# Differential attention: weights split into f16 pieces in row layout and turned by one DMA transpose per unit

## The chip, the cores and the metric

One Trainium2 chip (trn2), one core. The metric is device time in microseconds of one execution of the whole program, a median over runs. One profiled execution is shown beside it.

## The reference, cut to what matters

The program is one layer of a hybrid encoder trunk over 1024 tokens of width 1024: one input projection, four branches, a gated merge of the branches, cross attention over 256 memory tokens, a mixture of experts, and a final norm. The change lies in branch C, differential attention with 4 heads. Each head has two softmax maps over all 1024 keys; their difference multiplies the values:

```
s    = einsum('bhmqd,bhmkd->bhmqk', q_blk, kt) + bias
p    = softmax(s, axis=-1)
attn = p[:, :, 0] - lam * p[:, :, 1]
o    = einsum('bhqk,bhkd->bhqd', attn, vt)
...
o    = rmsnorm(o, norm_g) * (1.0 - lambda_init)
```

The bias is minus a slope times the distance of query and key. A merge adds, for each branch, sigmoid(h W_gate + b) times (branch W_up).

## The kernel before, in words

Matrix products in 16-bit floats are made exact enough by pieces: an operand is split into a high f16 piece and the f16 rest, and three products (high-high, high-low, low-high) are summed. Weights come from HBM in chunks of two 128-row blocks by 256 columns (256 KB) into four landing slots. ScalarE casts a chunk to its high piece (line 1356) and either VectorE (line 1942) or, for the panels named in `by_pool` (`merge01` to `merge03` and `nq` among them), GpSimd makes the low piece in two instructions (lines 2741 and 2743).

`plan_schedule` writes one list of steps, and each engine's program walks this one list and emits its own part of each step. So the order of the list is the order on every engine. `dense` cuts the matmuls of a list of weight panels into parts of six (line 787) and puts a part wherever the list `between` holds a `None`. Where a step needs another engine, it waits on a counter's mark (`wait_ge(*counter(...).at(...))`).

Differential attention is cut into NH x TT = 32 units, u = 8 h + qt: one head and one block of 128 queries. It is woven into the dense work of `merge(0)`: four panels, 16 "gate" groups of four parts each and 16 "up" groups of one part. A "gate" group's bank is evacuated by ScalarE's tanh (line 1377), an "up" group's by VectorE (line 1966), after which GpSimd adds it to the sum (line 2750). The first unit's scores are made in the dense stage ahead. The steps of a unit are these:

- `diff_qk` (lines 892 to 906 and 2254 to 2274): TensorE makes the scores of both maps m, two matmuls of 512 columns each (line 904), into banks 2 to 5. VectorE scales, adds the bias, writes the result to `DS[u % 2][:, m, :]` and takes the extreme of each row into `d_mx` (line 2271).
- `diff_exp` (line 1634): ScalarE's exp in place, once for each map, with the row sums into `d_l`.
- `diff_comb` (lines 2281 to 2286): VectorE takes the reciprocals of the sums, works out the factor of map 1, and adds map 1 times the factor to map 0 in place. It waits for the copy of the output of unit u-2 (`o`).
- `diff_tr` (lines 907 to 918, 1637 to 1644, 2288 to 2295): TensorE turns the eight 128x128 blocks of the combined f32 weights (line 917), four into bank 6 and four into bank 7; ScalarE copies each bank, times 16, to the high f16 piece (line 1643), and VectorE makes the low piece from the bank (line 2294). Both land in `DAT[u % 2]`.
- `diff_pv` (lines 919 to 930 and 1645 to 1651): TensorE multiplies with the values, 24 matmuls of 64 columns (line 928), into bank 6; ScalarE copies the result, times the reciprocal of the sum, to `DO` (line 1650).

For heads 2 and 3 a step `diff_stack` has SP copy keys and queries within the arena with 16 DMAs of 64 KB (lines 1272 and 1273).

The order around one unit u is written by hand: scores of u+1; `diff_tr` of u; exp of u+1; a part of matmuls; for some u the stacking; a part; comb of u+1; `diff_pv` of u; after each second unit one more part. So two units hold five parts.

SP issues each weight chunk at its `conv` step, after a wait that the chunk four earlier has been split (`lo_of`, line 1255). After the stage come `("fin", "diff")`, which norms the branch's output, and the GDN branch.

Of the kernel before, what the change touches and what calls it, by code (L numbers as in the profile page):

```python
# [24 lines left out]
P = 128  # L25
T = 1024
# [155 lines left out]
def plan_schedule(panels):  # L182
# [121 lines left out]
def build(nc, A, out, known):  # L304
# [15 lines left out]
    with ExitStack() as ctx:  # L320
# [67 lines left out]
        def scol(n):  # L388
# [55 lines left out]
        DAT = [(f16(BR + 16128 + 1024 * s, TT, P), f16(BR + 16640 + 1024 * s, TT, P)) for s in range(2)]  # L444
# [4 lines left out]
        d_mx = [scol(2) for _ in range(2)]  # L449
        d_l = [scol(2) for _ in range(2)]  # L450
# [47 lines left out]
            "diff": dict(o=DO, gate=None, tmp=DTMP, row=R_DIFFN, scale=0.8 / PSCALE, times=PSCALE, y=0),  # L498
# [119 lines left out]
        N_STACK = 16  # L618
        pe_mm = counter("pe_mm")
# [5 lines left out]
        def lo_of(c):  # L625
            return (pool_lo if c in pool_chunks else vec_lo).at(c)
# [129 lines left out]
        def _(pe):  # L756
            for step in schedule:
# [149 lines left out]
                elif what == "diff_tr":  # L907
                    u, r = step[1:]
                    q, v, a = counter("pe_diff"), counter("vec_diff"), counter("act_diff")
                    if r == 0:  # L910
                        pe.wait_ge(*v.at("comb", u))
                        if u:
                            pe.wait_ge(*a.at("o", u - 1))
                    elif u:
                        pe.wait_ge(*v.at("at", u - 1, 1))
                    for k in range(4):
                        tr = nc.tensor.transpose(PS[:, 6 + r, k * P:k * P + P], DS[u % 2][:, 0, (4 * r + k) * P:(4 * r + k + 1) * P], ident)  # L917
                    tr.then_inc(*q.mark("tr", u, r))
                elif what == "diff_pv":
# [317 lines left out]

        @block.sync
        def _(sp):
            for step in schedule:  # L1240
# [9 lines left out]
                elif step[0] == "conv":  # L1250
                    i, j = step[1:]
                    c = chunk0[i] + j
                    k = 2 * j
                    if c >= NLAND:
                        sp.wait_ge(*lo_of(c - NLAND))
                    for src, k0, c0 in panels[i]["parts"]:
                        if k0 <= k < k0 + src.shape[1]:
                            sp.dma_start(LAND[c % NLAND][:, :, c0:c0 + src.shape[2]], src[:, k - k0:k - k0 + 2, :])\
                                .then_inc(land[c % NLAND], 16)
# [85 lines left out]
        def _(act):  # L1345
            S = nc.scalar
            for step in schedule:
# [10 lines left out]
                elif what == "evac":  # L1358
# [48 lines left out]
                    elif name != "up":  # L1407
# [15 lines left out]
                        if g == 0:  # L1423
# [7 lines left out]
                            elif name == "nq":  # L1431
                                act.wait_ge(*counter("pe_diff").at("tr", NH * TT - 1, 1))
# [193 lines left out]
                elif what == "diff_exp":  # L1626
# [5 lines left out]
                    for m in range(2):  # L1632
                        act.wait_ge(*v.at("max", u, m))
                        S.activation(DS[u % 2][:, m, :], DS[u % 2][:, m, :], ACT.Exp, scale=-1.0,  # L1634
                                     bias=d_mx[u % 2][:, m:m + 1], accum_out=d_l[u % 2][:, m:m + 1])\
                            .then_inc(*a.mark("p", u, m))
                elif what == "diff_tr":
                    u, r = step[1:]
                    a, q = counter("act_diff"), counter("pe_diff")
                    act.wait_ge(*q.at("tr", u, r))  # L1640
                    if u >= 2:
                        act.wait_ge(*q.at("o", u - 2))
                    S.activation(DAT[u % 2][0][:, 4 * r:4 * r + 4, :], PS[:, 6 + r, :].rearrange("p (k n) -> p k n", k=4), ACT.Copy,  # L1643
                                 scale=PSCALE).then_inc(*a.mark("at", u, r))
                elif what == "diff_pv":
# [4 lines left out]
                    S.activation(DO[:, qt, h * 64:h * 64 + 64], PS[:, 6, 0:64], ACT.Copy, scale=d_rl[u % 2][:, 0:1])\  # L1650
# [258 lines left out]
        def _(dve):  # L1909
# [23 lines left out]
            for step in schedule:  # L1933
# [320 lines left out]
                elif what == "diff_qk":  # L2254
# [11 lines left out]
                    for m in range(2):  # L2266
                        dve.wait_ge(*q.at("s", u, m))
                        if u >= 2 and m == 0:
                            dve.wait_ge(*q.at("tr", u - 2, 1))
                            dve.wait_ge(*v.at("comb", u - 2))  # L2270
# [3 lines left out]
                            .then_inc(*v.mark("max", u, m))  # L2274
                elif what == "diff_comb":
# [12 lines left out]
                elif what == "diff_tr":  # L2288
                    u, r = step[1:]
                    v, a, q = counter("vec_diff"), counter("act_diff"), counter("pe_diff")  # L2290
                    dve.wait_ge(*a.at("at", u, r))
                    if u >= 2:
                        dve.wait_ge(*q.at("o", u - 2))
                    V.scalar_tensor_tensor(DAT[u % 2][1][:, 4 * r:4 * r + 4, :], PS[:, 6 + r, :].rearrange("p (k n) -> p k n", k=4),
# [655 lines left out]
```

## Time and profile before

| what | value |
|---|---|
| median of 3 runs | 2077.36 us |
| lowest and highest run | 2075.2 and 2079.83 us |
| profiled execution, span from first to last instruction | 2082.2 us |
| TensorE busy share of the span | 93% |
| VectorE, ScalarE, GpSimd | 67%, 52%, 16% |

Of the profiled execution only its span is given, which is its own time as far as the profile tells it. A busy share is the union of an engine's instructions over the span; it averages over stages with different limits. In rows of the trace, PE is TensorE's matmuls, PEld its weight loads, DVE VectorE, ACT ScalarE, POOL GpSimd, SPq DMA issues of SyncE.

### The profile page before, as it was taken

The page shows a single profiled execution, that of the slowest core. Times are in us where ns is not written, and L with a number is a line of the kernel's source. Part 1 is how long each engine was busy: PE and PEld are TensorE (multiplying, and loading weights), DVE is VectorE, ACT ScalarE, POOL GpSimd, SP SyncE. Part 2 cuts the span into 40 slices and gives each one's busy share as a digit, 9 for nine tenths or more (in the row PEclk, how much of TensorE's full clock was granted, in tenths as well). Part 3 has the DMA queues.
Part 4 walks back from the last instruction along what each step waited for, and adds up shares of the span by engine and source line. Part 5 has one row for each costly group of instructions (what it writes and reads, how often), then busy time and mean ns, then how long its engine had stood idle before and what let it go on. Part 6 is the DMA issues. An engine that isn't in the chain of part 4 may idle for free.

```text
span 2082.2 us, 32477 instructions
## 1 busy us (share of the span) xinstructions
PE 1934.1 (93%) x12820; PEld 1168.6 (56%) x12820; DVE 1398.2 (67%) x1799; ACT 1084.5 (52%) x1582; POOL 325.0 (16%) x292
## 2 busy tenths in 40 slices
PE   6999999999999999999999999896799999999991
PEld 3464565555544547787578855586355444444440
DVE  4545523899856687544452845436799999999996
ACT  4572323666656432212342534434488888888862
POOL 6000200444300513331000000000101111111103
PEclk9999999999999999999999999998799999999995
DMA  5411112211011442321521420413699999999976
GB/s 192 152 51 43 29 41 62 62 49 53 21 41 46 152 161 68 102 71 58 196 71 52 131 72 21 160 37 133 244 414 422 422 422 422 422 423 422 422 298 263
DMA packets 140520, 360.42 MB, mean 173 GB/s; under 512 B 38224, under 2 KB 91632, under 8 KB 113776
## 3 DMA queue, kind: packets, MB, share of 16 engines
q1 hardware_dynamic: 96608, 279.57, 35.5%
q10 hardware_dynamic: 34944, 46.14, 6.4%
q0 software_dynamic: 8848, 33.03, 4.1%
q8 instruction: 85, 1.39, 0.3%
q14 instruction: 35, 0.29, 0.0%
HBM read 307.85 MB, written 46.66 MB: 170 GB/s over the span
## 4 chain that ended last, share of the span: by engine, by line
PE 80%; DVE 8%; ACT 5%; issue 4%; DMA 1%; ACTq 1%; SPq 1%; DVEq 0%; POOL 0%; POOLq 0%
PE psum L787 40%; PE psum L1192 24%; ACT arena L1634 2%; PE psum L1181 1%; PE psum L1091 1%; PE psum L1116 1%; DVE arena L2286 1%; PE psum L1038 1%; PE psum L917 1%; PE psum L1023 1%; PE psum L804 1%; PE psum L1210 1%; PE psum L1032 1%; PE psum L989 1%; DVE arena L2386 1%
## 5 line engine op out<-in xcount | busy, mean ns | idle before, releaser
L787 PE MATMUL psum<-arena 128*128 128x512 f16 (+2 forms) x6000 | 1014.5, 326 | 7.2 <-DVE arena L2081 2.8
L787 PEld LDWEIGHTS psum<-arena 128*128 128x128 f16 x6000 | 569.7, 98 | 389.4 <-issue 22.1
L1192 PE MATMUL psum<-arena 128*128 128x512 f16 x2304 | 514.1, 382 | 15.4 <-issue 12.4
L744 DVE SCALAR_TENSOR_TENSOR arena<-arena 128x2048 f16<-128x2048 f32 x192 | 437.5, 2286 | 58.3 <-ACT arena L738 58.2
L738 ACT ACTIVATE arena<-arena 128x2048 f16<-128x2048 f32 x192 | 365.5, 1908 | 69.4 <-DMA arena<-in_w_dram 42.3
L1192 PEld LDWEIGHTS psum<-arena 128*128 128x128 f16 x2304 | 225.0, 99 | 282.5 <-issue 25.5
L1942 DVE SCALAR_TENSOR_TENSOR arena<-arena 128x512 f16<-128x512 f32 (+1 forms) x185 | 125.1, 695 | 123.9 <-ACT arena L1356 123.3
L2853 POOL DMA_INDIRECT arena<-xhat,arena x32 | 67.4, 2105 | 840.8 <-PE psum L1181 446.2
L1356 ACT ACTIVATE arena<-arena 128x512 f16<-128x512 f32 (+1 forms) x212 | 127.3, 616 | 40.7 <-DMA arena<-in_mix_out_dram 6.9
L1377 ACT ACTIVATE arena<-psum,arena 128x512 f32<-128x512 f32 x64 | 43.8, 685 | 153.9 <-PE psum L787 148.4
L1441 ACT ACTIVATE arena<-psum 128x512 f32<-128x512 f32 (+3 forms) x51 | 29.9, 585 | 119.3 <-PE psum L787 119.3
L1405 ACT ACTIVATE arena<-arena 128x256 f32<-128x256 f32 x64 | 26.7, 416 | 107.6 <-DVE arena L1978 106.6
L2741 POOL TENSOR_SCALAR arena<-arena 128x512 f32<-128x512 f32 x27 | 57.2, 2118 | 136.5 <-ACT arena L1356 136.5
L2271 DVE CUSTOM_DVE_ANT_0 arena<-psum,arena 128x1024 f32<-128x1024 f32 x64 | 75.6, 1219 | 1.7 <-PE psum L904 1.6
L1966 DVE SCALAR_TENSOR_TENSOR arena<-arena,psum 128x512 f32<-128x512 f32 x64 | 43.8, 684 | 49.1 <-PE psum L787 34.9
L1634 ACT ACTIVATE arena<-arena 128x1024 f32<-128x1024 f32 x64 | 72.9, 1147 | 6.8 <-DVE arena L2271 6.6
L1978 DVE SCALAR_TENSOR_TENSOR arena<-psum,arena 128x512 f32<-128x512 f32 x32 | 22.1, 690 | 63.0 <-PE psum L787 62.9
L1996 DVE SCALAR_TENSOR_TENSOR arena<-psum,arena 128x512 f16<-128x512 f32 x36 | 24.8, 689 | 58.0 <-ACT arena L1441 31.0
L1643 ACT ACTIVATE arena<-psum 128x512 f16<-128x512 f32 x64 | 34.7, 595 | 55.1 <-PE psum L917 34.3
L2813 POOL TENSOR_TENSOR arena<-arena 128x512 f32<-128x512 f32 x32 | 34.6, 1101 | 145.2 <-DMA arena<-gdn_inv 105.7
L1857 ACT ACTIVATE arena<-psum 128x512 f32<-128x512 f32 x64 | 38.2, 597 | 14.2 <-PE psum L1192 13.8
L1181 PE MATMUL psum<-arena 128*128 128x128 f32 x256 | 34.5, 279 | 10.0 <-DMA arena<-xhat,arena 10.0
(392 smaller groups left out, 2160.7 us busy)
## 6 DMA issues: line engine op xcount, KB each, us to landing
arena<-in_w_dram SPq DMA_DIRECT2D x192, 1024.0 KB, 11.9
arena<-in_merge_w_dram SPq DMA_DIRECT2D x64, 256.0 KB, 3.1
yrows<-arena ACTq DMA_DIRECT2D x32, 512.0 KB, 7.9
arena<-in_w_in_dram SPq DMA_DIRECT2D x48, 256.0 KB, 2.8
gdn_lq<-arena ACTq DMA_DIRECT2D x8, 1024.0 KB, 4.0
arena<-gdn_lq ACTq DMA_DIRECT2D x8, 1024.0 KB, 5.0
arena<-in_xattn_wkv_dram SPq DMA_DIRECT2D x32, 256.0 KB, 3.0
yrows<-arena POOLq DMA_DIRECT2D x1, 7680.0 KB, 24.1
```

The lines of the kernel that those rows point to most:

```text
L738: nc.scalar.activation(half_of(pieces(e, m)[0], half), half_of(XLAND[m], half), ACT.Copy, scale=WS).then_inc(w_hi[m], 1)
L744: nc.vector.scalar_tensor_tensor(half_of(lo, half), half_of(XLAND[m], half), WS, half_of(hi, half), ALU.mult, ALU.subtract).then_inc(w_lo[ ...
L787: mm = nc.tensor.matmul(bank[prt[0]:prt[1], c0:c1], lhs[a](k), rhs[b](k), start=(k == 0 and a + b == 0), stop=(k == nk - 1 and a == 1))
L1181: tr = nc.tensor.transpose(PS[:, k // 4, (k % 4) * P:(k % 4) * P + P], xs[:, k, :], ident)
L1192: mm = nc.tensor.matmul(PS[:, bank, :], left[a][:, k, :], right[b][:, k, columns], start=k + a + b == 0, stop=(k == n - 1 and a == 1))
L1356: S.activation(W[i % 2][0][:, 2 * j:2 * j + 2, 0:wide], LAND[c % NLAND][:, :, 0:wide], ACT.Copy, scale=WS).then_inc(*act_hi.mark(c))
L1377: S.activation(SG[gate_no[n] % 2], bank, ACT.Tanh, scale=0.5 / WS, bias=half_b[:, 8 * kind[1] + kind[2]:8 * kind[1] + kind[2] + 1]).then_i ...
L1634: S.activation(DS[u % 2][:, m, :], DS[u % 2][:, m, :], ACT.Exp, scale=-1.0, bias=d_mx[u % 2][:, m:m + 1], accum_out=d_l[u % 2][:, m:m + 1])\
L1942: V.scalar_tensor_tensor(W[i % 2][1][:, 2 * j:2 * j + 2, 0:wide], LAND[c % NLAND][:, :, 0:wide], WS, W[i % 2][0][:, 2 * j:2 * j + 2, 0:wid ...
L2271: V.tensor_tensor_reduce(out=DS[u % 2][:, m, :], in0=PS[:, 2 + 2 * m:4 + 2 * m, :].rearrange("p a b -> p (a b)"), in1=DWH[:, 896 - P * qt: ...
L2741: G.tensor_scalar(landed_c, landed_c, WS, None, ALU.mult).then_inc(*counter("pool_w_scaled").mark(chunk))
L2853: G.indirect_dma_start(XR[e % 2], None, XH_D, bass.IndirectOffsetOnAxis(IDX[:, e:e + 1], 0)).then_inc(rows_in[e % 2], 16)
```

## The change

Three things change. First, the combined weights of a unit are split into f16 pieces while they still lie in rows (queries in partitions): ScalarE casts to the high piece, GpSimd subtracts to get the low piece. Both go side by side, 128 x 2048 f16, into `DHL`, which occupies the memory of `DS[u % 2][:, 1, :]`. One DMA transpose, issued by SP, turns both into `DAT`. TensorE's transposes, and ScalarE's and VectorE's work on their banks, are gone. Second, the products with the values of unit u-1 come after the exp of u+1, one unit later, and alternate between banks 6 and 7. Third, the factor 16 enters as log 16 in the bias of the first map's exp, by a small instruction on VectorE (`top`), and SP issues weight chunks up to four ahead for the panels from `merge01` until `nq`.

```diff
-        diff += [("diff_qk", u + 1)] * more + [("diff_tr", u, 0), ("diff_tr", u, 1)] + [("diff_exp", u + 1)] * more + [None]
+        diff += [("diff_qk", u + 1)] * more + [("diff_turn", u)] + [("diff_exp", u + 1)] * more + [None]
+        diff += [("diff_pv", u - 1)] * (u > 0)
         if u % TT == 1 and 2 <= u // TT + 1 < NH:
             diff += [("diff_stack", u // TT + 1)]
-        diff += [None] + [("diff_comb", u + 1)] * more + [("diff_pv", u)] + [None] * (u % 2)
+        diff += [None] + [("diff_comb", u + 1)] * more + [None] * (u % 2)
+    diff += [("diff_pv", NH * TT - 1)]
...
+        DHL = [f16(BR + 12032 + 2048 * s + 1024, 2 * T) for s in range(2)]
+        DAT = [f16(BR + 16128 + 1024 * s, 2 * TT, P) for s in range(2)]
...
 TensorE, diff_pv
-                    pe.wait_ge(*v.at("at", u, 1))
+                    pe.wait_ge(turned[u % 2], 16 * (u // 2) + 16)
+                    if u >= 2:
+                        pe.wait_ge(*a.at("o", u - 2))
...
-                            mm = nc.tensor.matmul(PS[:, 6, 0:64], DAT[u % 2][x][:, k, :], DVT[y][:, k, h * 64:h * 64 + 64],
+                            mm = nc.tensor.matmul(PS[:, 6 + u % 2, 0:64], DAT[u % 2][:, x * TT + k, :], DVT[y][:, k, h * 64:h * 64 + 64],
...
 SP, conv
+                    here = chunk0[step[1]] + step[2]
+                    until = here + NLAND if first_ahead <= here < last_ahead else here
+                    for c in range(loaded, until + 1):
...
+                    loaded = max(loaded, until + 1)
+                elif step[0] == "diff_turn":
+                    u = step[1]
+                    sp.wait_ge(*counter("pool_diff").at("lo", u))
+                    if u >= 2:
+                        sp.wait_ge(*counter("pe_diff").at("o", u - 2))
+                    sp.dma_start_transpose(DAT[u % 2], DHL[u % 2]).then_inc(turned[u % 2], 16)
...
 ScalarE
-                        act.wait_ge(*v.at("max", u, m))
+                        act.wait_ge(*(v.at("max", u, 1) if m else v.at("top", u)))
...
+                elif what == "diff_turn":
+                    u = step[1]
+                    a, v = counter("act_diff"), counter("vec_diff")
+                    act.wait_ge(*v.at("comb", u))
+                    S.activation(DHL[u % 2][:, 0:T], DS[u % 2][:, 0, :], ACT.Copy).then_inc(*a.mark("hi", u))
...
 VectorE, diff_qk
                         if u >= 2 and m == 0:
-                            dve.wait_ge(*q.at("tr", u - 2, 1))
-                            dve.wait_ge(*v.at("comb", u - 2))
+                            dve.wait_ge(*counter("pool_diff").at("lo", u - 2))
+                        elif u >= 2:
+                            dve.wait_ge(turned[u % 2], 16 * (u // 2))
...
+                        if m == 0:
+                            dve.wait_ge(*v.at("max", u, 0))
+                            V.tensor_scalar(d_top[u % 2], d_mx[u % 2][:, 0:1], math.log(PSCALE), None, ALU.add).then_inc(*v.mark("top", u))
...
 GpSimd
+                elif what == "diff_turn":
+                    u = step[1]
+                    pool.wait_ge(*counter("act_diff").at("hi", u))
+                    G.tensor_tensor(DHL[u % 2][:, T:2 * T], DS[u % 2][:, 0, :], DHL[u % 2][:, 0:T], ALU.subtract)\
+                        .then_inc(*counter("pool_diff").mark("lo", u))
```

## Rows read from the trace of the kernel before

**Rows 1.** The page's first line: the span.

```profile
span 2082.2 us, 32477 instructions
```

**Rows 2.** Busy time by stretches, whole stage: length, then busy us (instructions) of each engine.

```profile
core 0: us, PE busy (x) PEld busy (x) DVE busy (x) ACT busy (x) POOL busy (x), PEclk, DMA share, GB/s
...
365.00:575.00 210.00, 197.51 (x1711) 114.82 (x1710) 181.69 (x310) 137.65 (x262) 85.26 (x54) 1.00 0.17 46
```

**Rows 3.** The chain of waits over two units: start us, us, what.

```profile
442.18 1.30 DVE arena L2286
443.52 1.09 PE psum L917 x8
...
449.22 1.37 issue
...
454.42 1.29 DVE arena L2286
```

**Rows 4.** Instructions in order of time, one unit and the next: start us, us, instruction.

```profile
444.52 1.22 DVE L2271 CUSTOM_DVE_ANT_0 arena<-psum,arena 128x1024 f32<-128x1024 f32 x1
...
446.32 1.15 ACT L1634 ACTIVATE arena<-arena 128x1024 f32<-128x1024 f32 x1
...
447.59 0.17 DVE L2281 RECIPROCAL arena<-arena 128x2 f32<-128x2 f32 x1 [0.64 <-ACT arena L1634]
...
447.79 0.22 DVE L2283 SCALAR_TENSOR_TENSOR arena<-arena 128x1 f32<-128x1 f32 x1
...
448.04 1.28 DVE L2286 SCALAR_TENSOR_TENSOR arena<-arena 128x1024 f32<-128x1024 f32 x1
...
449.30 0.69 DVE L1966 SCALAR_TENSOR_TENSOR arena<-arena,psum 128x512 f32<-128x512 f32 x1
```

**Rows 5.** Groups of instructions, the first five from 380 to 570 us: busy, mean ns | idle before.

```profile
L2741 POOL TENSOR_SCALAR arena<-arena 128x512 f32<-128x512 f32 x19 | 44.3, 2334 | 125.4 <-ACT arena L1356 125.4
...
L2294 DVE SCALAR_TENSOR_TENSOR arena<-psum,arena 128x512 f16<-128x512 f32 x61 | 39.2, 683 | 1.4 <-ACT arena L1643 1.4
L1643 ACT ACTIVATE arena<-psum 128x512 f16<-128x512 f32 x62 | 33.6, 595 | 54.4 <-PE psum L917 33.6 <-issue 20.8
...
L2743 POOL TENSOR_TENSOR arena<-arena 128x512 f16<-128x512 f32 x19 | 22.0, 1159 | 1.6
L2750 POOL TENSOR_TENSOR arena<-arena 128x512 f32<-128x512 f32 x15 | 19.1, 1274 | 31.0 <-DVE arena L1966 31.0
...
L1789 ACT ACTIVATE arena<-arena 128x1024 f16<-128x1024 f32 (+1 forms) x9 | 8.5, 954 | 6.4 <-DVE arena L1972 6.4
```

**Rows 6.** DMA issues of the whole trace: KB each, median us to landing.

```profile
arena<-arena SPq DMA_DIRECT2D x64, 64.0 KB, 2.0
...
xhat<-arena SPq DMA_DIRECT2D x8, 512.0 KB, 3.1
...
arena<-gdn_inv ACTq DMA_DIRECT2D x16, 128.0 KB, 5.2
...
gdn_diag<-arena ACTq DMA_DIRECT2D x2, 512.0 KB, 6.5
arena<-gdn_diag ACTq DMA_DIRECT2D x2, 512.0 KB, 5.7
```

**Rows 7.** SP's issues in order of time, first and last of 16 stacking DMAs.

```profile
462.33 0.51 SPq L1272 DMA_DIRECT2D arena<-arena  x1
...
472.42 0.59 SPq L1273 DMA_DIRECT2D arena<-arena  x1
```

**Rows 8.** TensorE in order of time, and busy time by stretches of 1 us.

```profile
1427.00 1.09 PE L1130 MATMUL psum<-arena 128*128 128x128 f32 x8 [2.66 <-DVE arena L1978]
...
1430.00:1431.00 1.00, 1.00 (x6) 0.75 (x5) 0.04 (x1) 0.00 (x0) 0.00 (x0) 0.50 0.00 0
...
1432.00:1433.00 1.00, 1.00 (x25) 0.99 (x24) 0.00 (x0) 0.28 (x1) 0.00 (x0) 0.98 0.07 16
```

**Rows 9.** Instructions in order of time at the end of the stage.

```profile
568.18 1.09 PE L917 MATMUL psum<-arena 128*128 128x128 f32 x8 [1.34 <-DVE arena L2286]
...
571.70 0.86 PE L928 MATMUL psum<-arena 128*128 128x64 f16 x24
```

More of the change, by code:

```diff
@@ L443, in build @@
         DS = [f32(BR + 12032 + 2048 * s, 2, T) for s in range(2)]
-        DAT = [(f16(BR + 16128 + 1024 * s, TT, P), f16(BR + 16640 + 1024 * s, TT, P)) for s in range(2)]
+        DHL = [f16(BR + 12032 + 2048 * s + 1024, 2 * T) for s in range(2)]
+        DAT = [f16(BR + 16128 + 1024 * s, 2 * TT, P) for s in range(2)]
         QSTACK = (f16(BR + 8192, 2, T), f16(BR + 18176, 2, T))
@@ L449, in build @@
         d_mx = [scol(2) for _ in range(2)]
+        d_top = [scol(1) for _ in range(2)]
         d_l = [scol(2) for _ in range(2)]
@@ L497, in build @@
             "gla": dict(o=GO, gate=GOGT, tmp=GTMP, row=R_GLAN, scale=1.0, times=1.0, y=1),
-            "diff": dict(o=DO, gate=None, tmp=DTMP, row=R_DIFFN, scale=0.8 / PSCALE, times=PSCALE, y=0),
+            "diff": dict(o=DO, gate=None, tmp=DTMP, row=R_DIFFN, scale=0.8, times=1.0, y=0),
             "gdn": dict(o=NO, gate=NZT, tmp=NTMP, row=R_GDNN, scale=1.0, times=1.0, y=1),
@@ L618, in build @@
         N_STACK = 16
+        turned = [sem(f"diff_turned{s}") for s in range(2)]
         pe_mm = counter("pe_mm")
@@ L906, in _ @@
                         mm.then_inc(*q.mark("s", u, m))
[L907 to L918, printed above, removed]
                 elif what == "diff_pv":
@@ L1236, in _ @@
             beyond(pe, block_beyond)
+        owner = [i for i, p in enumerate(panels) for _ in range(p["nk"] // 2)]
+        first_ahead, last_ahead = (chunk0[[p["name"] for p in panels].index(n)] for n in ("merge01", "nq"))
         @block.sync
         def _(sp):
+            loaded = 0
             for step in schedule:
@@ L1250, in _ @@
                 elif step[0] == "conv":
[L1251 to L1259, printed above, removed]
+                    here = chunk0[step[1]] + step[2]
+                    until = here + NLAND if first_ahead <= here < last_ahead else here
+                    for c in range(loaded, until + 1):
+                        i = owner[c]
+                        k = 2 * (c - chunk0[i])
+                        if c >= NLAND:
+                            sp.wait_ge(*lo_of(c - NLAND))
+                        for src, k0, c0 in panels[i]["parts"]:
+                            if k0 <= k < k0 + src.shape[1]:
+                                sp.dma_start(LAND[c % NLAND][:, :, c0:c0 + src.shape[2]], src[:, k - k0:k - k0 + 2, :])\
+                                    .then_inc(land[c % NLAND], 16)
+                    loaded = max(loaded, until + 1)
[5 more added lines that the diff above has]
+                    sp.dma_start_transpose(DAT[u % 2], DHL[u % 2]).then_inc(turned[u % 2], 16)
                 elif step[0] == "diff_stack":
@@ L1632, in _ @@
                     for m in range(2):
-                        act.wait_ge(*v.at("max", u, m))
+                        act.wait_ge(*(v.at("max", u, 1) if m else v.at("top", u)))
                         S.activation(DS[u % 2][:, m, :], DS[u % 2][:, m, :], ACT.Exp, scale=-1.0,
-                                     bias=d_mx[u % 2][:, m:m + 1], accum_out=d_l[u % 2][:, m:m + 1])\
+                                     bias=d_mx[u % 2][:, 1:2] if m else d_top[u % 2], accum_out=d_l[u % 2][:, m:m + 1])\
                             .then_inc(*a.mark("p", u, m))
[L1637 to L1644, printed above, removed]
+                elif what == "diff_turn":
[3 more added lines that the diff above has]
+                    S.activation(DHL[u % 2][:, 0:T], DS[u % 2][:, 0, :], ACT.Copy).then_inc(*a.mark("hi", u))
                 elif what == "diff_pv":
@@ L2287, in _ @@
                         .then_inc(*v.mark("comb", u))
[L2288 to L2294, printed above, removed]
-                                           PSCALE, DAT[u % 2][0][:, 4 * r:4 * r + 4, :], ALU.mult, ALU.subtract).then_inc(*v.mark("at", u, r))
                 elif what == "gdn_conv":
```

6 lines of the change are left out of this document (3 added, 3 removed).

## The prediction

> **What bounds the kernel now.** The execution shown has a span of 2082.2 us [rows 1]; the runs have a median of 2077.36, so 4.8 less. I work out a difference in the span and put it on the median. Only one stage changes: 32 units of differential attention from about 365 to 573 us, woven into the matmuls of merge 0. I first read the table by stretches: TensorE is busy 197.5 of 210 us at clock 1.00, VectorE 181.7, ScalarE 137.7, GpSimd 85.3 [rows 2]. So TensorE looks like the bound, with VectorE close behind. Then I read the chain of waits, to see whether it runs through TensorE alone. It doesn't. Two units take 12.24 us (the combining step starts at 442.18 and again at 454.42), and within them the chain passes from VectorE to TensorE's transposes, on through matmuls, and over ScalarE's exponentials back to VectorE [rows 3]. There are about 16 such pairs. The reader is to see two loops of nearly one length: TensorE's own work, and the hand-over comb, transpose, copy, exp, comb. Taking work off TensorE shortens only the first.
>
> **The change, part by part.**
>
> *Removed from each unit:* eight transposes on TensorE, 1.09 us [rows 3]; two copies on ScalarE of 0.595 and two subtractions on VectorE of 0.683 [rows 5]. TensorE's work per pair falls from 11.5 (197.5/210 of 12.24) by 2.2 to 9.3. Were TensorE the only bound, 2.2 plus its 0.7 of idling, times 16, would be 47 us. That is the gain offered.
>
> *Loop A, one unit, VectorE and ScalarE.* comb(u), then the m=0 maximum of u+1, the new tiny add (`top`), the m=1 maximum, exp, reciprocal, factor, comb(u+1). By the order of time: 1.28 for the comb, 1.22 for a maximum, 1.27 from the start of the second exp to the reciprocal, 0.45 from there to the comb [rows 4]. The tiny add resembles the reciprocal and the factor, 0.17 and 0.22; I take 0.2, since the wait on the maximum before it exposes it. Less the overlap of neighbours on VectorE this makes 5.6, and 6.2 in the half of the units in which the 0.69 evacuation of an "up" group stands between [rows 4]. A pair needs 11.8 to 11.9 us, against 12.24 now. So whatever the DMA does, the stage can gain no more than about 0.35 x 16 = 6 us: VectorE's and ScalarE's removed work (2.7 and 2.4 a pair) lies off this loop, and `top` is on it.
>
> *Loop B, two units, new.* The pieces lie in the buffer of map m=1, so VectorE's m=1 maximum of unit u now waits until the DMA has read unit u-2. Behind that wait in VectorE's queue stand the evacuation and the next comb; ScalarE's second exp waits for the maximum, and behind it stand the next weight cast and the gate's tanh. The loop is: maximum 1.22, exp to reciprocal 1.27, to the comb 0.45, comb 1.28 [rows 4]; then the new hi cast of 128x1024 on ScalarE, about 1.0 (0.954 for such a cast); then the new subtraction on GpSimd, of which half the size takes 1.159, so 2.3 [rows 5]; then the DMA, X, from issue to landing. Sum 7.5 + X.
>
> *GpSimd's queue.* The subtraction takes its place behind weight pieces (2.33 and 1.16 each, 19 in 31 units) and adds (1.27, 15) [rows 5]. A weight piece waits for ScalarE's cast, which stands behind the second exp: about 0.6 + 3.5 = 4.1 from there, where the way over comb and cast takes 2.7. So it puts 1.4 on the loop, and 2.6 with an add beside it. I take 2.0 a turn of the loop. GpSimd's own total per pair, 5.5 now (19 x 3.49 and 15 x 1.27 over 31 units) and 4.6 more, is 10.1 and stays under the period. **Loop B is 9.5 + X per pair.** It is longer than today's 12.24 as soon as X is over 2.7 us.
>
> *X.* No transposing DMA is in the trace. From below: a 64 KB move within the arena lands in 2.0 us, and 512 KB in whole rows in 3.1. From above: 512 KB cut into 128-byte pieces takes 6.5 one way and 5.7 back, and 128 KB cut so takes 5.2 [rows 6], which over the 2.0 of the 64 KB row is 3.1 ns for each of 1024 pieces. This DMA must break 512 KB (128 rows of 4 KB) into sixteen 256-byte blocks a row, 2048 pieces; it is nearest to the row of 512 KB in small pieces read back, so I take 5.7. The ends are 3.1 and, at 3.1 ns over 2048 to 4096 pieces plus 2.0, 8.4 to 14.8. Nothing below 2.0 is plausible.
>
> The Trainium skill has a rule that bears on it. In "Advanced Engine Details and Errata", section X-Bar Transpose (TRN2), it says "TRN2 transpose DMAs are as fast as regular DMAs". By it X would be the 3.1 of the whole-row copy and the stage would lose little; no run shows a transpose yet, so this is the first rival below.
>
> *SP's queue.* SP now waits for GpSimd's subtraction each unit. Weight loads behind it are issued four chunks ahead, and a chunk lasts over one unit, so I cost that at nothing; the cover is gone only if a turn takes several units. Twice (units 9 and 17) the 16 stacking DMAs stand ahead of the next turn: from 462.33 to 472.42 and its 0.59, 10.7 us [rows 7], against 7.7 between turns. That makes the next turn 3 us late, of which I count 1.5 each, so 3.
>
> *End of the stage.* Now the last products start 3.5 us after the last transposes start (568.18 to 571.70) [rows 9], filled with matmuls. Afterwards nothing is left to fill: hi 1.0, lo 2.3, X 5.7 make 9.0, so +5.5. TensorE idles; `fin` follows shifted.
>
> *The clock.* TensorE would idle 15.2 - 9.3 = 5.9 us a pair, in pieces of 3 us and more. Around 1427 us a gap of 2.66 was followed by a granted clock of 0.50 although work had resumed, back to nearly full by 1432 to 1433 [rows 8]. So parts of this stage will run at 1.2 instead of 2.4 GHz. With half the work at the lower level it is 9.3 x 1.5 = 14, still inside the period; what lies on the path (the products, 0.7 to 0.9 us, ahead of the comb that waits for their copy) costs some. I count 0.3 a pair, 5.
>
> **Sum:** loop B 9.5 + 5.7 = 15.2, less 12.24, is 3.0, times 16 is 48; plus 3, 5.5 and 5: **+62 us**. On the median, 2139.
>
> **The rivals.**
>
> *Transposing costs a plain copy.* X = 3.1 [rows 6]: pair 12.6, +0.4 x 16 = 6; end 1.0 + 2.3 + 3.1 - 3.5 = 2.9; SP's queue, 4. About +13, 2090; X of 4 gives 2108. For it: the data is the same, and the engines of the DMA are mostly free here. Against: rows with small pieces are twice as slow. Chance 0.23.
>
> *Slow transposes.* X = 11, between 8.4 and 14.8: pair 20.5, +8.3 x 16 = 132, end +11; about 2222. It includes that the one issue isn't the single cheap thing it looks like, and SP is held for long to make it. Chance 0.16. The Trainium skill's "VectorE: DVE Perf Modes", The three transpose paths, speaks against the change: it gives a 128x128 block 390 ns on TensorE and 1309 ns by DMA, and advises TensorE. Here eight blocks take TensorE 1.09 us. An estimate from that page, sixteen blocks one after another at 1.309, would be 21 us, and the time near 2390; I count it in the tail of this rival.
>
> *Half clock throughout.* If the gaps keep TensorE at 1.2 GHz for the whole stage, its work per pair is about 18.6 instead of 9.3 and becomes the bound: +6.4 x 16 = 102, plus the end: 2185. Against: as the gaps fill, the clock should come back. Chance 0.08.
>
> *Faster.* This decides once loop B is under loop A's 11.85 a pair: X at most 2.35 with GpSimd's queue as counted, 4.3 if that queue adds nothing. Then the m=1 maximum and the second exp set the pace. It gives -6, or -7 at 11.8, less an end of +2: 2072 at best. For it stands only the 64 KB row, and that a queue can turn out emptier than counted. Chance 0.07. Between it and the plain copy, with X near 2.5, lies no change: 0.04.
>
> **How the numbers follow.** The forecast has 0.42: 2139. About 0.2% (4 us) is what a measurement of this kernel can tell from no change. The range leaves out faster, same (0.11) and the far half of the slow rival (0.08): from 2086, just under the plain copy, to 2220. Slower by over 0.2%: 0.42 + 0.23 + 0.16 + 0.08 = 0.89; within 0.2%: 0.04; faster: 0.07.
>
> **What would show it.** In the profile after: the new DMA rows with about 5.7 us to landing (this decides most); a pair of combs 15 us apart; VectorE's m=1 maximum waiting for that DMA and TensorE's products waiting for it in nearly every unit; TensorE's busy share near 61% with stretches at clock 0.5; GpSimd's subtraction at 2.3 us, its wait now short; span of the other stages unchanged. Wrong would be: combs 11.9 apart (loop A, X small), TensorE with no idle time, or a maximum that waits for GpSimd rather than for the DMA, in which case GpSimd's queue is the term that I mis-sized.

## The result and the profile after

The changed kernel takes 2129.39 us (median of 4 runs, 2127.02 to 2131.4), the kernel before 2077.94 in 4 runs (2075.2 to 2079.83). The ratio is 1.0233 [1.0215, 1.0251]: the change costs 51 us. The profiled execution of the changed kernel took 2127.59 us.

The page's first lines for the changed kernel, to be read against [rows 1]: span, and busy time of each engine.

```profile
span 2125.5 us, 31916 instructions
...
PE 1928.3 (91%) x12564; PEld 1150.2 (54%) x12564; DVE 1370.6 (64%) x1767; ACT 1087.4 (51%) x1550; POOL 384.2 (18%) x324
```

Busy time by stretches, the same one as in [rows 2], the whole stage as it is now, and 10 us that hold the end of a pause (460 to 465.3) and the work behind it:

```profile
365.00:575.00 210.00, 155.81 (x1168) 79.56 (x1166) 129.86 (x233) 114.73 (x189) 116.38 (x70) 0.86 0.50 103
365.00:625.00 260.00, 195.87 (x1465) 98.82 (x1463) 155.50 (x280) 140.99 (x231) 144.22 (x90) 0.86 0.49 102
460.00:470.00 10.00, 4.68 (x33) 2.48 (x34) 2.90 (x5) 2.33 (x7) 0.90 (x1) 0.50 0.79 167
```

TensorE and VectorE are both much less busy than in [rows 2] (155.8 for 197.5 us, 129.9 for 181.7), yet the stage is longer; GpSimd is busier (116.4 for 85.3). No engine is full, so no engine's work is the bound. The granted clock is 0.86, and 0.50, the lower of TensorE's two levels (1.2 GHz), in places.

The costliest groups of instructions from 380 to 610 us: busy us, mean ns | idle time before and what ended it. They stand against [rows 5].

```profile
L792 PE MATMUL psum<-arena 128*128 128x512 f16 x445 | 127.1, 436 | 0.7 <-ACT arena L1385 0.7
L2277 DVE CUSTOM_DVE_ANT_0 arena<-psum,arena 128x1024 f32<-128x1024 f32 x60 | 73.3, 1221 | 23.3 <-DMA arena<-arena 22.8
...
L2777 POOL TENSOR_TENSOR arena<-arena 128x1024 f16<-128x1024 f32 x30 | 64.0, 2133 | 24.6 <-ACT arena L1649 24.4
...
L2742 POOL TENSOR_SCALAR arena<-arena 128x512 f32<-128x512 f32 x19 | 32.1, 1690 | 52.8 <-ACT arena L1364 52.8
L1649 ACT ACTIVATE arena<-arena 128x1024 f16<-128x1024 f32 x30 | 31.7, 1056 | 44.5 <-DVE arena L2295 36.1 <-PE psum L792 8.3
L923 PE MATMUL psum<-arena 128*128 128x64 f16 x720 | 31.0, 207 | 58.0 <-DMA arena<-arena 58.0
...
L2290 DVE RECIPROCAL arena<-arena 128x2 f32<-128x2 f32 x30 | 5.0, 166 | 53.9 <-ACT arena L1655 52.6 <-ACT arena L1642 1.3
```

The new operations are the subtraction L2777 at 2.13 us and the hi cast L1649 at 1.06. The idle column says where the time is: TensorE's products L923 waited 58.0 us for the transposing DMA, VectorE's maximum L2277 22.8 us for the same DMA, and the reciprocal L2290 52.6 us, no longer for the exponential [rows 4] but for the output copy L1655, which stands behind it on ScalarE.

The DMA issues of the stage: kind and count, KB each, median us to landing.

```profile
arena<-arena SPq DMA_DIRECT2D x43, 64.0 KB, 2.0
...
arena<-arena SPq DMA_TRANSPOSE x32, 4.3
```

The disputed price X is 4.3 us. The chain of waits over one turn: start us, us, what. It answers to [rows 3].

```profile
458.77 1.70 POOL arena L2777
460.47 4.80 DMA arena<-arena
465.28 0.05 issue
465.32 1.46 PE psum L923 x24
466.79 2.57 PE psum L792 x6
469.38 0.69 ACT arena L1385
470.07 0.53 ACT arena L1364
470.60 0.08 issue
470.67 1.50 POOL arena L2742
472.17 0.07 issue
472.25 1.16 POOL arena L2744
473.41 1.24 POOL arena L2751
474.64 2.10 POOL arena L2777
476.76 4.25 DMA arena<-arena
```

From landing to landing: the products, six matmuls at half clock, the gate's tanh, a weight cast, three pieces of GpSimd's other work, the subtraction, the DMA. The transposing DMA now ends the wait at two places. The waits from 380 to 625 us (engine, line waited for: us in total, times, longest):

```profile
PE psum L923 <- DMA arena<-arena: 61.8, 19, 8.9
...
DVE arena L2277 <- DMA arena<-arena: 22.8, 10, 7.3
```

Of the ten landings on the chain from 441 to 622 us, seven release TensorE's products and three VectorE's maximum. In one stretch, from 485 to 518 us, no landing and nothing of GpSimd is on the chain: it runs over VectorE and ScalarE alone, with the tiny add and the output copy in it, one unit after another:

```profile
487.98 0.17 DVE arena L2283
...
488.23 2.38 ACT arena L1642 x4
490.61 0.21 ACT arena L1655
```

There the combs are 6.1 to 7.0 us apart (484.92 to 511.49 for four units, 13.3 a pair). The turn of the first chain in order of time, with the stacking DMAs on SP (idle time before and its releaser in brackets):

```profile
455.98 1.63 DVE L2295 SCALAR_TENSOR_TENSOR arena<-arena 128x1024 f32<-128x1024 f32 x1
...
459.15 0.59 SPq L1281 DMA_DIRECT2D arena<-arena  x1
459.79 0.58 SPq L1259 DMA_DIRECT2D arena<-in_merge_w_dram  x1
...
460.47 3.03 SPq L1267 DMA_TRANSPOSE arena<-arena  x1
...
465.32 1.46 PE L923 MATMUL psum<-arena 128*128 128x64 f16 x24 [8.49 <-DMA arena<-arena]
465.41 1.23 DVE L2277 CUSTOM_DVE_ANT_0 arena<-psum,arena 128x1024 f32<-128x1024 f32 x1 [6.47 <-DMA arena<-arena]
...
466.60 4.51 PE L792 MATMUL psum<-arena 128*128 128x512 f16 x12
...
468.67 1.28 DVE L2295 SCALAR_TENSOR_TENSOR arena<-arena 128x1024 f32<-128x1024 f32 x1
```

The subtraction for the transpose issued at 460.47 had ended at 455.93; SP was still at the 16 stacking DMAs and a weight load. So the turn is 4.5 us late, both engines stand still for 6.5 to 8.5 us, and the two combs are 12.7 us apart where the others are 6.0 to 8.3, with one of 9.8 near the start. There are two such pauses (12.7 and 13.2). Twelve matmuls behind it take 4.51 us; the granted clock of this stretch is 0.50.

**The balance.** The last unit's products start at 621.67 instead of 571.70 [rows 9], 50.0 later. From the starts of the combs: the first is 1.6 later (374.43 for 372.82); from first to last it is 238.3 us for 194.0, +44.3; from the end of the last comb to the last products 7.6 for 3.6, +4.0. Together 49.9. The first matmuls of the next stage are 48.7 later and those of three stages behind it 48.0, so the loss is all made in this one. (The two profiled spans differ by 43.3 us, so in these executions 4.7 are regained in the stages behind; the medians differ by 51.)

### The profile page after: what moved, and what is told of

Read it like the earlier page. It is cut to its first block, busy times and chain, and to the rows that moved or that the text cites. A ratio compares the mean times of both kernels' runs of the same rounds, so it can differ in the third digit from the quotient of the medians.

```text
span 2125.5 us, 31916 instructions
## 1 busy us (share of the span) xinstructions
PE 1928.3 (91%) x12564; PEld 1150.2 (54%) x12564; DVE 1370.6 (64%) x1767; ACT 1087.4 (51%) x1550; POOL 384.2 (18%) x324
## 4 chain that ended last, share of the span: by engine, by line
PE 76%; DVE 8%; ACT 4%; DMA 4%; POOL 3%; issue 3%; ACTq 1%; SPq 1%; DVEq 0%; POOLq 0%
PE psum L792 37%; PE psum L1187 24%; DMA arena<-arena 3%; POOL arena L2777 1%; PE psum L1176 1%; PE psum L1086 1%; PE psum L1111 1%; PE psum L1033 1%; PE psum L1018 1%; ACT arena L1642 1%; PE psum L809 1%; PE psum L1205 1%; POOL arena L2742 1%; PE psum L1027 1%; DVE arena L2277 1%
## 5 line engine op out<-in xcount | busy, mean ns | idle before, releaser
L792 PE MATMUL psum<-arena 128*128 128x512 f16 (+2 forms) x6000 | 1039.6, 331 | 7.9 <-DVE arena L2086 2.8
L792 PEld LDWEIGHTS psum<-arena 128*128 128x128 f16 x6000 | 574.3, 99 | 411.1 <-issue 52.9
L1187 PEld LDWEIGHTS psum<-arena 128*128 128x128 f16 x2304 | 224.4, 98 | 281.5 <-issue 23.1
L1364 ACT ACTIVATE arena<-arena 128x512 f16<-128x512 f32 (+1 forms) x212 | 127.1, 615 | 41.3 <-DMA arena<-in_xattn_wo_dram 6.5
L2277 DVE CUSTOM_DVE_ANT_0 arena<-psum,arena 128x1024 f32<-128x1024 f32 x64 | 78.1, 1221 | 25.9 <-DMA arena<-arena 22.8
L923 PE MATMUL psum<-arena 128*128 128x64 f16 x768 | 32.8, 206 | 61.8 <-DMA arena<-arena 61.8
L2777 POOL TENSOR_TENSOR arena<-arena 128x1024 f16<-128x1024 f32 x32 | 68.2, 2133 | 82.3 <-ACT arena L1649 82.1
L923 PEld LDWEIGHTS psum<-arena 128*128 128x128 f16 x768 | 29.7, 106 | 74.3 <-DMA arena<-arena 71.5
L1649 ACT ACTIVATE arena<-arena 128x1024 f16<-128x1024 f32 x32 | 33.8, 1056 | 46.4 <-DVE arena L2295 38.0
```

The costliest lines, as they stand in the source:

```text
L792: mm = nc.tensor.matmul(bank[prt[0]:prt[1], c0:c1], lhs[a](k), rhs[b](k), start=(k == 0 and a + b == 0), stop=(k == nk - 1 and a == 1))
L923: mm = nc.tensor.matmul(PS[:, 6 + u % 2, 0:64], DAT[u % 2][:, x * TT + k, :], DVT[y][:, k, h * 64:h * 64 + 64], start=k + x + y == 0, stop ...
L1187: mm = nc.tensor.matmul(PS[:, bank, :], left[a][:, k, :], right[b][:, k, columns], start=k + a + b == 0, stop=(k == n - 1 and a == 1))
L1364: S.activation(W[i % 2][0][:, 2 * j:2 * j + 2, 0:wide], LAND[c % NLAND][:, :, 0:wide], ACT.Copy, scale=WS).then_inc(*act_hi.mark(c))
L2277: V.tensor_tensor_reduce(out=DS[u % 2][:, m, :], in0=PS[:, 2 + 2 * m:4 + 2 * m, :].rearrange("p a b -> p (a b)"), in1=DWH[:, 896 - P * qt: ...
L2777: G.tensor_tensor(DHL[u % 2][:, T:2 * T], DS[u % 2][:, 0, :], DHL[u % 2][:, 0:T], ALU.subtract)\
```

## The experiments

All ratios are to the kernel before on the same chip, with 95% intervals. The theory in all of them is that of the prediction: the way comb, hi, lo, DMA and back through the shared buffer sets the pace ("comb" is the combining step, "hi" and "lo" the high and low pieces). The rivals are GpSimd's queue, the stacking on SP, single waits, and TensorE's clock. Where a kernel leaves work out, its expectation says which. Durations in the text that no fence shows are from the same executions' instructions in order of time.

**A plain copy in place of the transpose.** Same bytes, same queue, same waits.

```diff
-sp.dma_start_transpose(DAT[u % 2], DHL[u % 2])
+sp.dma_start(DAT[u % 2].rearrange("p a b -> p (a b)"), DHL[u % 2])
```

> The DMA transpose is replaced by a plain copy of the same 512 KB between the same buffers, so the weights reach TensorE unturned (the turning is left out). If the loop over the shared buffer (maximum of map 1, exp, comb, cast, subtraction, DMA, maximum of map 1) sets the pace, each us off the landing time is one us off a pair: landing 3.1 instead of 4.3 us gives -1.2 x 16 = -19, about 2110, with the DMA's waits shorter. If the pace is GpSimd's queue or TensorE's lower clock, it stays within 5 us of 2129.

Measured 2111.91 us, 1.0138 [1.0119, 1.0157]. The DMA issues of this kernel in the stage:

```profile
arena<-arena SPq DMA_DIRECT2D x32, 512.0 KB, 2.9
```

The landing falls by 1.4 us, the distance from first to last comb by 18.7 (219.6 for 238.3): 1.2 a pair. Of these, 5.1 us fall in the two stacking pauses (10.8 and 10.0 for 12.7 and 13.2); elsewhere it is 0.9 a pair. So most of the landing time lies on the path. One more thing changes with the edit: issuing the copy holds SP for 0.47 us where the transpose held it for 1.85 in the median, and this run doesn't separate the two. The rest of the loss is there without any transposing.

**The low piece on VectorE.** GpSimd is freed of 2.13 us a unit; VectorE does it in 1.27.

```diff
-pool.wait_ge(*counter("act_diff").at("hi", u))
-G.tensor_tensor(DHL[u % 2][:, T:2 * T], ...)
+dve.wait_ge(*counter("act_diff").at("hi", u))
+V.tensor_tensor(DHL[u % 2][:, T:2 * T], ...)
```

> VectorE instead of GpSimd makes the low piece (about 1.3 us instead of 2.13), behind the maxima of the next unit in its queue. If GpSimd's queue in front of the subtraction is what made the loop longer than I had summed (10.7 instead of 9.5 us beside the DMA), a pair falls from 15.0 to about 13 us: -32, about 2097. If VectorE, which takes 2.6 us a pair back, becomes the bound or the queue mattered little, it is -13 or less (only 0.85 us saved a unit): 2116 or more.

Measured 2136.39 us, 1.0255 [1.0238, 1.0273]: no gain at all. The waits of this kernel from 380 to 600 us (engine, line waited for: us in total, times, longest):

```profile
POOL arena L2747 <- ACT arena L1364: 159.7, 18, 63.7
PEld psum L923 <- DMA arena<-arena: 71.9, 23, 9.7
PE psum L923 <- DMA arena<-arena: 60.6, 22, 9.2
...
DVE arena L2277 <- DMA arena<-arena: 25.4, 15, 7.5
```

GpSimd now idles, and the waits for the DMA are as long as ever. The subtraction stands on VectorE in a queue with the maxima; that its place there costs what its shorter duration gives is my reading, not shown. GpSimd's queue by itself isn't the term.

**Weight work off GpSimd.** The three later merge panels are prepared without GpSimd.

```diff
-if p["name"] in ("lx", "lg", "merge01", "merge02", "merge03", "nq")
+if p["name"] in ("lx", "lg", "nq")
```

> The low pieces of the weight panels merge01 to merge03 are made by VectorE in one instruction of 0.69 us instead of by GpSimd in two of together 3 us or more; the subtraction stays on GpSimd and finds its queue empty but for the adds. If waiting behind weight pieces is the missing term of the loop, a pair falls from 15.0 to about 13: -30, about 2100. If the rest of the loop (the DMA and the shared buffer) is the whole of it, it stays above 2122.

Measured 2127.46 us, 1.0212 [1.0195, 1.0229], some 4 us less; this interval overlaps that of the change as it stands, so the gain isn't clear of noise. A pause of 13.1 us appears at the first comb, and the rest of the stage is 9 us shorter, 3 of them in the two stacking pauses. So the weight pieces in the chain above are worth at most 0.6 us a pair, and partly paid back.

**No stacking of heads 2 and 3.**

```diff
-if u % TT == 1 and 2 <= u // TT + 1 < NH:
+if False:
```

> Left out: the 32 DMAs that stack keys and queries of heads 2 and 3 (these heads then use the stacks of heads 0 and 1). In the trace after, the transpose of unit 10 was issued about 4.5 us after its subtraction, behind these issues on SP. If this costs what it shows, twice, the time falls by 6 to 9 us, to about 2122. If the buffer loop absorbs it, less than 3 us.

Measured 2121.32 us, 1.0182 [1.0165, 1.0199], so the 32 stacking DMAs cost 10 to 11 us, 5 each time. The two pauses of 12.7 and 13.2 become 7.7. First to last comb is 228.0 us, so a steady pair is 14.7.

**Pieces in memory of their own** (on the kernel without stacking, whose staging memory is free then): the maximum of map 1 waits for no DMA. The hi cast of u waits instead until the pieces of u-2 have been read.

```diff
-DHL = [f16(BR + 12032 + 2048 * s + 1024, 2 * T) for s in range(2)]
+DHL = [f16(BR + 1024 * s, 2 * T) for s in range(2)]
...
-                        elif u >= 2:
-                            dve.wait_ge(turned[u % 2], 16 * (u // 2))
```

> To be read against e4_no_stacking (the same is left out), which frees the memory of the projected queries and keys: the pieces get memory of their own there, so the maximum of map 1 no longer waits for the DMA; only the cast two units later does. If the loop over the shared buffer sets the pace, as I predicted, this gives 15 us or more below e4 (ratio to before 1.018), so 1.011 or less. If the DMA holds the unit as long by the other way, TensorE's products in its queue and the comb that waits for their copied output, it is within 5 us of e4, ratio 1.016 to 1.019.

Measured 2119.85 us, 1.0186 [1.0161, 1.0211], the same as without stacking alone, where I had put 1.011 or less if this loop set the pace. The wait that closed my loop can be taken away and the runs show no gain (in the profiled executions the combs' distance is 225.5 us for 228.0).

**No wait for the output copy.** Four buffers for the reciprocals, so the comb of u waits for the copy of u-4.

```diff
-        d_rl = [scol(2) for _ in range(2)]
+        d_rl = [scol(2) for _ in range(4)]
...
-                    if u >= 2:
-                        dve.wait_ge(*a.at("o", u - 2))
+                    if u >= 4:
+                        dve.wait_ge(*a.at("o", u - 4))
```

> The reciprocals get four buffers instead of two, so the comb waits for the output copy of unit u-4 instead of u-2. In the trace after, VectorE waited for that copy in 30 of 32 units, and the copy stands behind the second exp: at least 0.3 us a unit that my loops left out. If this is on the path: -9 to -20, ratio to before 1.014 to 1.019 (after: 1.0233). If the buffer loop absorbs it: within 3 us of after.

Measured 2136.4 us, 1.026 [1.0241, 1.0279]: no gain. The 52.6 us that the reciprocal waited for the copy were, taken alone, a place to wait and not a cause.

**Both waits gone** (and no stacking).

> The edits of e5 and e6 at once, on e4 (the stacking of heads 2 and 3 is left out). Each alone gave nothing. If the landed DMA reaches the comb of unit u+2 by two ways of nearly one length (over the maximum of map 1, and over the products and the copy of their output), removing both must give what neither did: -12 us or more against e4, ratio 1.012 or less. If GpSimd's queue or TensorE's wait in its own order holds the pace, it stays near e4's 1.018.

Measured 2118.95 us, 1.0185 [1.0166, 1.0204]. I had expected these two as parallel ways, so that taking away both would give 12 us or more; it doesn't. (In the profiled executions, 2116.7 us here and 2122.94 without stacking alone, it is 222.0 us from first to last comb for 228.0; the medians show at most a few us.) In order of time, this kernel, one turn:

```profile
443.97 1.46 PE L923 MATMUL psum<-arena 128*128 128x64 f16 x24 [3.10 <-DMA arena<-arena]
...
445.25 3.55 PE L792 MATMUL psum<-arena 128*128 128x512 f16 x12
...
447.54 0.69 ACT L1385 ACTIVATE arena<-psum,arena 128x512 f32<-128x512 f32 x1 [1.24 <-PE psum L792]
...
448.63 1.03 PE L909 MATMUL psum<-arena 128*128 128x512 f16 x4
448.83 1.06 ACT L1654 ACTIVATE arena<-arena 128x1024 f16<-128x1024 f32 x1 [0.61 <-PE psum L792]
448.90 0.69 DVE L1976 SCALAR_TENSOR_TENSOR arena<-arena,psum 128x512 f32<-128x512 f32 x1 [1.96 <-PE psum L792]
449.50 1.46 PE L792 MATMUL psum<-arena 128*128 128x512 f16 x6
449.50 1.22 DVE L2280 CUSTOM_DVE_ANT_0 arena<-psum,arena 128x1024 f32<-128x1024 f32 x1
```

A third way shows in this timeline. TensorE waits for the DMA in its own queue (here 3.10 us; 49.2 us in all from 380 to 600), and the merge matmuls stand behind that wait. When they come, at first below full clock (12 in 3.55 us here, 2.75 at full clock in the kernel before), ScalarE's tanh and VectorE's evacuation wait for them, and the hi cast of the next unit (its comb ended at 446.94, it started at 448.83, at the end of a wait put down to TensorE) and the next maximum stand behind those two. Read so, the landing of the DMA holds up the next unit through the merge work that was meant to fill the time. The chain of the changed kernel agrees: seven of its ten landings go on through the products and, but for the last of the stage, the merge matmuls. No run moves the merge matmuls ahead of that wait, which would test it.

**Stacking spread out**: three of its DMAs a unit over six units.

```diff
-        if u % TT == 1 and 2 <= u // TT + 1 < NH:
-            diff += [("diff_stack", u // TT + 1)]
+        if 1 <= u % TT <= 6 and 2 <= u // TT + 1 < NH:
+            diff += [("diff_stack", u // TT + 1, u % TT - 1)]
```

> The 16 stacking DMAs of a head are issued three a unit over six units instead of at once. Nothing is left out. If the two pauses between combs of about 13 us instead of 7.6 come from SP's queue, they go: -9 to -11 as in e4, ratio about 1.018. If the DMAs themselves (not their issue) disturb, it stays above 1.021.

Measured 2128.11 us, 1.0215 [1.0196, 1.0233]: at most 4 of the 11 us come back, and with overlapping intervals that isn't clear of noise. The two pauses of 12.7 and 13.2 become 7.7 and 7.8, but new ones of 9.7 and 9.3 us stand at the changes of head, where TensorE's scores wait for the last stacked part (9.8 us in two waits).

**TensorE kept busy.** Eight matmuls of 448 columns, whose results nothing reads, stand ahead of the wait for the DMA.

```diff
+                    if u:
+                        for _ in range(8):
+                            nc.tensor.matmul(PS[:, 6 + u % 2, 64:512], ...)
                     pe.wait_ge(turned[u % 2], 16 * (u // 2) + 16)
```

> The kernel after the change, with eight extra matmuls of 448 columns into the unused part of the products' bank ahead of the wait for the DMA (1.5 us a unit of added work at 2.4 GHz, most of it inside the wait). If the lower granted clock (0.86 in the stage) is on the path, the clock rises to 1.0, parts of 12 matmuls take 2.6 instead of up to 4.5 us, and the time falls by 8 to 15 us: ratio 1.016 to 1.020. If the clock costs what I predicted (5 us), it falls by less than the added matmuls cost where TensorE did not wait: 1.022 to 1.030.

Measured 2131.23 us, 1.0249 [1.0226, 1.0272]. Busy time by stretches, and the matmul group of this kernel:

```profile
365.00:575.00 210.00, 180.80 (x1366) 93.68 (x1367) 131.22 (x238) 116.00 (x192) 118.71 (x72) 0.95 0.51 105
```

```profile
L792 PE MATMUL psum<-arena 128*128 128x512 f16 x428 | 109.2, 400 | 1.1 <-ACT arena L1388 1.1
```

The clock rises from 0.86 to 0.95 and a matmul falls from 436 to 400 ns, and no time comes of it; I had put 1.016 to 1.020 if the clock was on the path. What the added matmuls cost (352 ns each, not all in idle time) and what the clock gives can't be told apart here.

**The mends together**: the low piece on VectorE as one multiply and subtract, no `top`, four reciprocal buffers, stacking spread.

> Low piece on VectorE with the factor 16 (as before the change, so the tiny add is gone), four buffers of reciprocals, stacking spread. If the terms add up (11 for stacking, 10 for the output wait, 0.2 a unit for the tiny add, GpSimd's queue), the stage is about 8 us longer than before the change: 1.003 to 1.008. If the landing time of the DMA in the buffer loop remains the pace (7.5 - 0.9 + 4.3 and about 2 for VectorE's order, 12.9 a pair), 1.008 to 1.012.

Measured 2115.65 us, 1.0163 [1.0145, 1.0181]: 0.7% better than the change as it stands, and short of both ranges that I had given. Against the spread stacking alone (1.0215) the other three parts bring 0.5%, clear of noise, though two of them gave nothing alone and `top` wasn't tried alone. Nothing of GpSimd is on this kernel's chain from 484 to 600 us. So waits that gave nothing singly do cost something together; which of the three it takes no run separates. The landing is 4.3 us as before.

**Two transposes** on top of that: hi is turned as soon as it is cast, lo on its own.

```diff
+                    sp.wait_ge(*counter("act_diff").at("hi", u))
+                    sp.dma_start_transpose(DAT[u % 2][:, 0:TT, :], DHL[u % 2][:, 0:T]).then_inc(turned[u % 2], 16)
                     sp.wait_ge(*counter("vec_diff").at("lo", u))
+                    sp.dma_start_transpose(DAT[u % 2][:, TT:2 * TT, :], DHL[u % 2][:, T:2 * T]).then_inc(turned[u % 2], 16)
```

> On e8: the high piece is turned by a DMA of its own as soon as it is cast, the low piece by a second, 256 KB each. Nothing is left out. If the landing after the low piece falls from 4.3 to about 3 us and is on the path: -1.2 a pair, -19, ratio 1.006 to 1.009 (e8: 1.0163). If two DMAs cost SP and the landing as much as one, no change.

Measured 2094.71 us, 1.0065 [1.005, 1.008]. The DMA issues of this kernel:

```profile
arena<-arena SPq DMA_TRANSPOSE x64, 3.1
```

Half the size lands in 3.1 us instead of 4.3, and the first of the two is issued before the low piece is made. From first to last comb it is 208.4 us, 16.7 less than with the mends alone. Most combs stand 5.5 to 7.3 us apart; five gaps are longer, two of them (10.6 and 9.2) at the changes of head. This is the best form of the new scheme, a full 1.0% under the one before it, and still slower than the kernel before.

**Two transposes, TensorE kept busy.**

> e11 with the extra matmuls of e10. If both terms are real and the pace is then that of VectorE and ScalarE (loop A, 11.9 a pair without the tiny add less than that), the ratio comes down to 1.000 to 1.004. If VectorE's order or the extra matmuls bound, it is that of e11 or above.

Measured 2104.29 us, 1.011 [1.0095, 1.0126], worse by 0.45%. Busy time by stretches of this kernel:

```profile
365.00:575.00 210.00, 193.62 (x1503) 101.42 (x1501) 170.07 (x256) 128.24 (x211) 77.80 (x50) 0.96 0.57 112
```

At this pace TensorE is near its bound (193.6 of 210 us busy); that the added work finds no free place is my reading. The gain that I had expected if lower clock and landing were all (1.000 to 1.004) doesn't come.

## Why the prediction was right, and where its terms were off

**The direction and the main term held, the closing of the loop did not.** I had forecast +62 us, and +51 came. The time freed on TensorE turned into waiting for the DMA (58.0 us), VectorE's and ScalarE's freed time into waiting for each other. The plain copy and the two transposes show the DMA's duration on the path. But I had written that VectorE's maximum of map 1 waits for the DMA in nearly every unit: it did so 10 times in some 30 units, 22.8 us, and the run without that wait gained nothing. TensorE's busy share of 61% was forecast for a pair, and the table has 74% (155.81 of 210): the same matmuls take longer, 127.1 us for 445 of line 792 where the kernel before took 105.7 for 455.

**That the total came so near is in part luck.** X, the baseline, the number of pairs and the end were taken 29 us too long together, the rest of the loop with the clock, stacking and the start 18 too short.

**X was mis-sized:** 5.7 taken, 4.3 measured. The row I took as nearest, 512 KB in small pieces read back [rows 6], is not what I took it for: the kernel before reads gdn_diag back from DRAM in whole rows of 4 KB (line 1756), and the first of its two reads was issued 0.37 us behind a 1024 KB write on the same queue. Of the two 512 KB rows only the way out, 6.5 us, is in 128-byte pieces. So 5.7 was a value between two bounds and no nearest row. The same bytes as a plain copy within the arena take 2.9. Over the pairs between the first and last comb (15.5) this is 22 us too much. The Trainium skill says in "Advanced Engine Details and Errata", X-Bar Transpose (TRN2), that a transposing DMA is as fast as a regular one; by the runs it is not here, 4.3 against 2.9 us from issue to landing for the same 512 KB. Its table in "VectorE: DVE Perf Modes", The three transpose paths, gives 1309 ns for one 128x128 block by DMA; sixteen blocks in one DMA took 4.3 us here, so the estimate of 21 us by that figure doesn't hold, while its advice to use TensorE does: the best form with the DMA is still 0.65% slower.

**The rest of the loop was mis-sized the other way:** 9.5 taken beside the DMA, and 14.7 - 4.3 = 10.4 measured without stacking, which adds 14 us over 15.5 pairs. In it lies the clock, which I had as 5 us on its own. What I had not counted is that the output copy, for which the comb waits, now stands behind the second exp (610.78 for that exp's start to 612.31 for the reciprocal in the last unit, 1.53 where I took 1.27) and, above all, that TensorE waits for the DMA in order, so that merge matmuls, tanh and evacuation come late and stand before the next cast and maximum. I had written that the loop is closed by the shared buffer, with 2.0 for GpSimd's queue. The runs without the shared buffer's wait, without GpSimd's subtraction, and without the output copy's wait each gained nothing; without GpSimd's weight work it was 4 us, within noise. With the subtraction off GpSimd, the output copy's wait gone and the tiny add gone at once, 0.5% came. So there seem to be several ways of almost one length from the landing to the next unit. A shorter landing shortens all of them that lead through it.

**The baseline.** I compared with 12.24 us from one pair of combs; all 31 gaps give 194.0 / 15.5 = 12.5. That took 4 us too much.

**Stacking was mis-sized:** 3 taken, 10 to 11 measured. I halved the lateness, as if the next units would make up for it. Here nothing did: the turn behind waits its full 4.5 us at SP, and the next transpose waits behind it too, issued at 464.24 (its subtraction had ended at 460.90).

**The end** was 5.5 taken, 4.0 measured: X was smaller.

**Loop A was mis-sized:** 11.8 to 11.9 a pair taken, 13.3 in the stretch from 485 to 511 us in which VectorE and ScalarE set the pace. The output copy stands in it, which I had left out, and so does **the tiny add** (0.154 us for 0.2). That is 0.8 a pair above the 12.5 of before, with no landing on the chain. **The subtraction and the cast** were 2.13 and 1.06 for 2.3 and 1.0.

The terms put right: 48 - 22 + 14 - 4 - 1.5 (15.5 pairs, not 16) is 34.5 for the steady part, where the combs without stacking give 228.0 - 194.0 = 34.0. With 10.3 for stacking, 4.0 for the end and 1.6 for the start it is 50. This is bookkeeping and no proof: the 10.4 is what the measured pair leaves beside the landing, so the sum has to close.

**What stays open.** The third way was read from the chain and one timeline, not isolated by a run, and neither is which of its parts closes it when both waits are gone, or which of the mends together gave the 0.5%. The price of the lower clock by itself isn't shown either: on the chain, twelve matmuls behind a landing take 4.2 to 4.4 us where 2.75 is full clock, but the only means tried adds work to the same queue.

## What to carry to other kernels

Ask of work that is moved to a DMA which engine waits for the landing in its own order, and what stands behind that wait; work that was meant to hide the DMA may be held by it. Where several ways of nearly one length seem to lead from a late event to the next turn, don't judge a wait by its length or by removing it alone; bring the event forward first: here two smaller DMAs, the first issued earlier, gave 1.0%, several removals together 0.5% and single ones nothing. And a queue that issues DMAs in order makes whatever stands behind it late once the loop has no slack: here 16 small issues cost 5 us each time.

## What the runs showed of the hardware that I had not expected

- A DMA transpose of 512 KB of f16 within the arena lands in 4.3 us, a plain copy of the same in 2.9, a transpose of 256 KB in 3.1.
- Issuing a transpose of 512 KB holds SP for 1.3 to 3.0 us (median 1.85; 3.03 above), one of 256 KB mostly 1.25, where a plain copy of 512 KB holds it for 0.47 and one of 64 KB mostly for 0.59. Loads and stacking behind it on SP start later by that. The transpose's issue is 1.4 us longer than the plain copy's, and so is its landing; whether the one is the cause of the other no run shows.
- GpSimd's scaling of 128x512 took 2334 ns a piece before [rows 5] and 1690 in the changed kernel, in which VectorE is less busy; with the busier VectorE of the two transposes it was 2225. But VectorE's busy share doesn't decide it: from 380 to 600 us it was busy 169 us with the low piece on VectorE alone and 170 with the mends together, and the scaling took 1699 and 2185. The instruction and the sizes are the same; the cause is open.
- The granted clock went to 0.50 behind a wait of 8.49 us, and a wait of 3.10 us was followed by twelve matmuls at 296 ns each, where full clock has 229 (twelve in 2.75 us in the kernel before).
